# A two-block network on one core: the second block reordered up to its attention

**Profile.** How to read it: one execution, slowest core, us unless ns; L and a number is a source line. 1 busy time by engine, 2 the same in 40 slices (tenths; PEclk the granted TensorE clock), 3 DMA queues, 4 the chain that set the end, 5 groups by cost and what they waited for, 6 DMA issues and landing times.

```text
span 2047.3 us, 28946 instructions
## 1 busy us (share of the span) xinstructions
PE 1711.4 (84%) x10051; PEld 1465.9 (72%) x10051; DVE 1185.3 (58%) x1640; ACT 880.5 (43%) x1444; POOL 1161.4 (57%) x482
## 2 busy tenths in 40 slices
PE   2874796999999975699999985998959798677878
PEld 2653356999999974588888865996748654477877
DVE  6687302999300048888888877944972472245453
ACT  2233103555555579944555433436423251132332
POOL 0568004799978830088888865854924300165666
PEclk9897977999999999999999996988976799789889
DMA  7673213455555530055555552533413202333543
GB/s 271 223 261 131 83 63 132 157 177 169 184 174 185 184 102 0 0 170 192 192 194 195 192 174 98 183 121 119 155 66 123 83 1 82 123 123 124 164 134 134
DMA packets 79490, 288.75 MB, mean 141 GB/s; under 512 B 8769, under 2 KB 9281, under 8 KB 79298
## 3 DMA queue, kind: packets, MB, share of 16 engines
q1 hardware_dynamic: 78160, 283.51, 41.4%
q10 hardware_dynamic: 1266, 4.36, 0.6%
HBM read 285.75 MB, written 2.10 MB: 141 GB/s over the span
## 4 chain that ended last, share of the span: by engine, by line
PE 68%; DVE 13%; ACT 7%; POOL 4%; issue 3%; DMA 3%; ACTq 1%; SPq 0%; DVEq 0%; POOLq 0%
PE PS L322 19%; PE PS L323 18%; PE PS L324 18%; PE PS L320 6%; POOL low L1637 4%; ACT X L968 4%; DMA ring<-in_stream 2%; DVE region L1476 2%; PE PS L412 1%; DVE region L1470 1%; ACT high L808 1%; PE PS L475 1%; PE PS L731 1%; DVE hTl L1121 1%; PE PS L704 1%
## 5 line engine op out<-in xcount | busy, mean ns | idle before, releaser
L1637 POOL TENSOR_TENSOR low<-ring,high 128x1024 fp32r<-128x1024 f32 x448 | 1119.2, 2514 | 867.9 <-ACT high L808 867.8
L808 ACT ACTIVATE high<-ring 128x1024 fp32r<-128x1024 f32 x448 | 471.0, 1057 | 484.9 <-PE PS L324 375.5
L322 PE MATMUL PS<-hTh,high 128*128 128x256 f32 (+1 forms) x1728 | 500.5, 290 | 72.4 <-POOL low L1637 36.7
L323 PE MATMUL PS<-hTl,high 128*128 128x256 f32 (+1 forms) x1728 | 498.2, 288 | 0.0
L324 PE MATMUL PS<-hTh,low 128*128 128x256 f32 (+1 forms) x1728 | 497.6, 288 | 0.0
L322 PE MATMUL PS<-high,hTh 128*128 128x512 f32 (+1 forms) x960 | 382.8, 399 | 50.7 <-POOL low L1637 30.6
L322 PEld LDWEIGHTS PS<-hTh,high 128*128 128x128 f32 (+1 forms) x1728 | 331.6, 192 | 75.5 <-DVE hTl L1121 35.5
L323 PE MATMUL PS<-low,hTh 128*128 128x512 f32 (+1 forms) x960 | 379.1, 395 | 0.0
L324 PE MATMUL PS<-high,hTl 128*128 128x512 f32 (+1 forms) x960 | 378.5, 394 | 0.0
L323 PEld LDWEIGHTS PS<-hTl,high 128*128 128x128 f32 (+1 forms) x1728 | 331.4, 192 | 0.0
L324 PEld LDWEIGHTS PS<-hTh,low 128*128 128x128 f32 (+1 forms) x1728 | 330.9, 192 | 0.0
(11 more groups left out here) (251 smaller groups left out, 1592.3 us busy)
## 6 DMA issues: line engine op xcount, KB each, us to landing
ring<-in_stream SPq DMA_DIRECT2D x536, 512.0 KB, 3.3
X<-in_x SPq DMA_DIRECT2D x1, 1024.0 KB, 4.9
region<-in_band ACTq DMA_DIRECT2D x1, 1024.0 KB
result<-X ACTq DMA_DIRECT2D x1, 1024.0 KB, 6.4
X<-result ACTq DMA_DIRECT2D x1, 1024.0 KB, 5.4
result<-X SPq DMA_DIRECT2D x1, 1024.0 KB, 4.0
region<-in_skeys ACTq DMA_DIRECT2D x1, 512.0 KB
region<-in_consts ACTq DMA_DIRECT2D x1, 352.0 KB, 2.8
```

What stands on the lines that cost most here:

```text
L322: pe.matmul(out_, sh, mh, start=start, stop=False, **kw)
L323: pe.matmul(out_, sh, ml, start=False, stop=False, **kw)
L808: act.activation(high[:, b % RING, :], ring[:, b % RING, :], ACT.Copy).then_inc(rounded[b % RING], 1)
L1637: pool.tensor_tensor(low[:, b % RING, :], ring[:, b % RING, :], high[:, b % RING, :].bitcast(F32), ALU.subtract).then_inc(left[b % RING], 1)
```

**Starting point.**

| | before |
|---|---|
| measured, median of 3 runs | 2046.76 us |
| the profiled execution's own time | 2049.1 us |
| its span in the trace | 2047.3 us |
| mean granted TensorE clock | 0.913 |
| busy: PE (TensorE) / VectorE / ScalarE / GpSimd | 1711.4 / 1185.3 / 880.5 / 1161.4 us |
| chain of waits: PE / VectorE / ScalarE / GpSimd | 68% / 13% / 7% / 4% |

**Task.**

```python
h = rms_norm_2(x, norm1_g)
proj = h @ w_in                                   # widths 1344 (rx), 1344 (rgate), 1024 (q), 6 x 256, 48, 2 x 1024
rx = causal_dwconv(rx, rnn_conv_w, rnn_conv_b)    # 4 taps
r = sigmoid(blockwise(rx, w_a) + b_a)             # 16 blocks of 84 x 84
i = sigmoid(blockwise(rx, w_x) + b_x)
log_a = 8.0 * r * log_sigmoid(lam)                # the decay
u = sqrt(-expm1(2.0 * log_a)) * (i * rx)
hr = scan(h = exp(log_a) * h + u)                 # over the tokens
y_rnn = (hr * gelu(rgate)) @ w_rnn_out
# nsa: q, k normed; k, v compressed by a small matrix product and gelu; softmax over 15
# compressed keys; then two attentions; gates = sigmoid of 48 columns
x = x + (sigmoid(mg_rnn) * y_rnn + sigmoid(mg_attn) * nsa(...) @ w_attn_out) @ w_out
```

**Patch.** The recurrent gates move between `r15` and `r16`, in banks 4 to 7 of PSUM, with their weights laid out as four quarters of four blocks each. The convolution reads its block from PSUM, not from a copy in SBUF. The decay's constants, which depend on weights alone, are computed in the first microseconds of the kernel, between the blocks `ada0` and `ada1`. The decay itself is an exponential on ScalarE during `r16` to `r31`, in place of tanh, add, reciprocal and scale; multiplications, square root and scan go in four parts of four blocks. Gelu of the recurrent gate goes behind `z0` and `z1`. `q2`, `k2` and `c2` are turned among `z5` to `z8`, and the steps of the compressed keys stand among `ro0` to `ro3`. Semaphores of the turnings are merged.

```diff
+            def recurrent_gates():
+                for n in range(RB):
+                    q = n // 4
+                    if n % 4 == 0:
+                        wait_loaded(pe, "rgate", q)
...
+                    pe.wait_ge(sem("conv_done"), n + 1)
+                    if n >= 4:
+                        pe.wait_ge(sem("rgate_kept"), 2 * (n - 3))
+                    for k in range(2):
+                        last = pe.matmul(PS[0:RW, 4 + n % 4, k * S:(k + 1) * S], w[:, k, n % 4, :],
+                                         XC[0:RW, n, :], start=True, stop=True)
...
             for i in range(2 * RB):
-                if i >= 4:
-                    pe.wait_ge(sem("r_kept"), i - 3)
+                if i == RB:
+                    recurrent_gates()
+                if 4 <= i < RB + 4:
+                    pe.wait_ge(sem("conv_done"), i - 3)
+                elif i >= RB + 4:
+                    pe.wait_ge(sem("r_kept"), i - RB - 3)
...
-            pe.wait_ge(sem("z2_kept"), 2 * Z2B)
-
-            pe.wait_ge(sem("rec_out"), 1)
-
+            for i in range(6):
+                z2(i)
             transposes("q2", N2, "n2_filled", 1)
-            pe.wait_ge(sem("q2_kept"), KC)
+            z2(6)
+            pe.wait_ge(sem("turned_kept"), kept_by("q2", KC))
             transposes("k2", N2, "n2_filled", 2)
-            pe.wait_ge(sem("k2_kept"), KC)
+            z2(7)
+            pe.wait_ge(sem("turned_kept"), kept_by("k2", KC))
             transposes("c2", N2, "n2_filled", 3)
-            pe.wait_ge(sem("c2_kept"), 2 * KC)
+            z2(8)
+            pe.wait_ge(sem("turned_kept"), kept_by("c2", 2 * KC))
...
+            ro(0)
             pe.wait_ge(sem("hidden_kept"), 3)
...
+            ro(1)
             pe.wait_ge(sem("kcmp_normed"), 1)
...
+            ro(2)
             pe.wait_ge(sem("kcmp_kept"), 1)
...
+            ro(3)
+            transposes("pz", PZ, "cmp_probs", 1)
+            pe.wait_ge(sem("turned_kept"), kept_by("pz", KC))
             pe.wait_ge(sem("rec_gated"), 4)
...
+            def decay(n):
+                act.activation(RX[0:RW, n, :], RT[0:RW, n, :], ACT.Exp,
+                               scale=sp[0:RW, 6, n:n + 1]).then_inc(sem("decay_exp"), 1)
...
+            for i in range(RB, 2 * RB):
+                name, q = f"r{i // QUARTERS}", i % QUARTERS
+                wait_product(name, q)
+                act.activation(RGT[0:RW, i - RB, :], PS[0:RW, i % 4, 0:S], ACT.Copy).then_inc(sem("r_kept"), 1)
+                k = i - RB
+                if k < 6:
+                    for n in range(3 * k, min(3 * k + 3, RB)):
+                        decay(n)
+                elif k < 12:
+                    for n in range(3 * (k - 6), min(3 * (k - 6) + 3, RB)):
+                        root(n)
+                else:
+                    j = k - 12
+                    act.wait_ge(sem("tanh_done"), RB)
+                    act.wait_ge(sem("xc_used"), j + 1)
+                    act.activation(four(XC, j), four(RT, j), ACT.Sqrt).then_inc(sem("root_tanh"), 1)
...
+            for i in range(2, 6):
+                z2(i)
+            act.activation(NSG[:, :, :], NSG[:, :, :], ACT.Sigmoid)
+            act.wait_ge(sem("z2_kept"), 10)
             act.wait_ge(sem("rec_out"), 1)
...
             for n in range(RB):
-                dve.wait_ge(sem("r_kept"), n + 1)
-                link(dve.tensor_scalar(XC[0:RW, n, :], RX[0:RW, n, :], col("cw", 3 * RB + n, RW), col("cb", n, RW),
+                wait_used(dve, f"r{n // QUARTERS}", n % QUARTERS)
+                link(dve.tensor_scalar(XC[0:RW, n, :], PS[0:RW, n % 4, 0:S], col("cw", 3 * RB + n, RW), col("cb", n, RW),
                                        ALU.mult, ALU.add))
                 for k in (1, 2, 3):
-                    ins = dve.scalar_tensor_tensor(XC[0:RW, n, k:S], RX[0:RW, n, 0:S - k],
+                    ins = dve.scalar_tensor_tensor(XC[0:RW, n, k:S], PS[0:RW, n % 4, 0:S - k],
...
-            link(dve.tensor_scalar(flat(RX), flat(RT), 1.0, None, ALU.add))
-            link(dve.reciprocal(flat(RX), flat(RX)))
-            dve.wait_ge(sem("root_tanh"), 1)
-            link(dve.tensor_tensor(flat(XC), flat(XC), flat(RX), ALU.mult))
-            link(dve.scalar_tensor_tensor(flat(IT), flat(XC), 2.0, flat(IT), ALU.mult, ALU.mult))
-            link(dve.tensor_scalar(flat(RT), flat(RX), 2.0, -1.0, ALU.mult, ALU.add))
-            for n in range(RB):
-                ins = dve.tensor_tensor_scan(XC[0:RW, n, :], RT[0:RW, n, :], IT[0:RW, n, :], 0.0, ALU.mult, ALU.add)
+            for j in range(4):
+                link(dve.scalar_tensor_tensor(four(IT, j), four(RX, j), 1.0, four(IT, j), ALU.add, ALU.mult))
+                dve.wait_ge(sem("root_tanh"), j + 1)
+                link(dve.tensor_tensor(four(IT, j), four(IT, j), four(XC, j), ALU.mult))
+                for n in range(4 * j, 4 * j + 4):
+                    ins = dve.tensor_tensor_scan(XC[0:RW, n, :], RX[0:RW, n, :], IT[0:RW, n, :], 0.0, ALU.mult, ALU.add)
```

More of the change, by code:

```diff
@@ L92, in plan @@
     order += [f"u{m}" for m in range(U_BLOCKS)] + [f"v{m}" for m in range(U_BLOCKS)]
-    order += [f"r{i}" for i in range(R_BLOCKS)] + ["z0", "z1", "rgate"] + [f"z{i}" for i in range(2, Z2B)]
+    order += [f"r{i}" for i in range(R_BLOCKS // 2)] + ["rgate"] + [f"r{i}" for i in range(R_BLOCKS // 2, R_BLOCKS)]
+    order += [f"z{i}" for i in range(Z2B)]
     order += ["cmp"] + [f"ro{i}" for i in range(4)] + ["ao0", "ao1", "oo0", "oo1"]
@@ L162, in build_program @@
         adaT = sb("adaT", [P, 48])
+        sp = sb("sp", [P, 8, RB])
         tiny = sb("tiny", [P, 64])
@@ L245, in build_program @@
         IT = take(RB, S)
-        sp = take(8, RB)
         M2 = XN2
@@ L326, in build_program, with turned_by, kept_by @@
         hT = Pair((hTh[:, :, :], hTl[:, :, :]))
+        TURNS = ("n1", "qk1", "m1", "n2", "n3", "q2", "k2", "c2", "pz", "m2", "n4")
+        def turned_by(tag, n):
+            return KC // 2 * TURNS.index(tag) + n
+        def kept_by(tag, n):
+            i = TURNS.index(tag)
+            return KC * (i + (i > TURNS.index("c2"))) + n
         normed1 = Z[:, 0, 0:KC * S].rearrange("p (c s) -> p c s", c=KC)
@@ L414, in transposes @@
                     if c % 2:
-                        last.then_inc(sem(f"{tag}_turned"), 1)
+                        last.then_inc(sem("turned"), 1)
             def ada(j):
@@ L685, in z2 @@
             def z2(i):
-                if i < 2:
-                    pe.wait_ge(sem("r_kept"), 2 * RB + T)
-                else:
+                if i == 1:
+                    pe.wait_ge(sem("r_kept"), RB + T)
+                elif i >= 2:
                     pe.wait_ge(sem("z2_kept"), 2 * (i - 1))
                 token_major(f"z{i}", hT, lambda t, o: 4 + (2 * i + t) % 4)
[L692 to L698, removed]
-            for n in range(RB):
[L700 to L711, removed]
+            for i in range(6):
                 z2(i)
-            pe.wait_ge(sem("z2_kept"), 2 * Z2B)
-            pe.wait_ge(sem("rec_out"), 1)
             transposes("q2", N2, "n2_filled", 1)
-            pe.wait_ge(sem("q2_kept"), KC)
+            z2(6)
+            pe.wait_ge(sem("turned_kept"), kept_by("q2", KC))
             transposes("k2", N2, "n2_filled", 2)
-            pe.wait_ge(sem("k2_kept"), KC)
+            z2(7)
+            pe.wait_ge(sem("turned_kept"), kept_by("k2", KC))
             transposes("c2", N2, "n2_filled", 3)
-            pe.wait_ge(sem("c2_kept"), 2 * KC)
+            z2(8)
+            pe.wait_ge(sem("turned_kept"), kept_by("c2", 2 * KC))
             for q in range(QUARTERS):
@@ L737, in _, with ro @@
                 free_slot("cmp", q, last)
-            for i in range(4):
+            def ro(i):
                 pe.wait_ge(sem("fours_split"), i + 1)
@@ L833, in keep_turned @@
                 for c in range(KC // 2):
-                    act.wait_ge(sem(f"{tag}_turned"), c // 2 + 1)
+                    act.wait_ge(sem("turned"), turned_by(tag, c // 2 + 1))
                     kw = {}
@@ L1007, in _ @@
             keep_turned("n3", normed2, lambda c: col("n1", c))
[L1009 to L1014, removed]
+            for i in range(RB):
+                ahead(f"r{i // QUARTERS}", i % QUARTERS)
@@ new lines, in _ @@
+            act.wait_ge(sem("decay_ready"), 1)
+            for n in range(RB):
+                if n % 4 == 3:
+                    wait_used(act, "rgate", n // 4)
+                else:
+                    act.wait_ge(sem("rgate_done"), n + 1 - n // 4)
+                act.activation(RT[0:RW, n, :], PS[0:RW, 4 + n % 4, 0:S], ACT.Sigmoid,
+                               bias=col("ba", n, RW)).then_inc(sem("rgate_kept"), 1)
+                act.activation(IT[0:RW, n, :], PS[0:RW, 4 + n % 4, S:2 * S], ACT.Sigmoid,
+                               bias=col("bx", n, RW)).then_inc(sem("rgate_kept"), 1)
+                if n % 4 == 3 and n >= 7:
+                    ahead("rgate", n // 4)
@@ new lines, in _, with root, four @@
```

(112 more changed lines are left out.)

38 lines of the change are left out of this document (19 added, 19 removed).

**Estimate beforehand.** From input norm to attention (1230 to 1637 us) TensorE bounds the time where fed, elsewhere VectorE's serial recurrence and softmax steps. Gains of 8, 20 and 32 us gave 2046.8 - 60 = 1987 us, range 1965 to 2015.

**Effect.** Faster: a run takes 2.8% less time than it did.

The changed kernel took 1990.37 us, the median of four runs (1979.42 to 1994.15), against 2046.97 us before: a ratio of 0.9715, with a 95% interval from 0.9673 to 0.9756. That is 56.6 us less. Its runs span 14.7 us (those of the kernel before 5.3 us here and up to 13.8 us beside later runs), so single differences under 7 us are read from the traces by stage and not from the medians. The profiled execution has a span of 1986.5 us and a mean granted clock of 0.931 (before 0.913).

The account below looks back on a forecast made before the run.

Parts of the forecast that it names:

- the first term: Second block's input: moving the decay constants to the start removes about 12 us there, costs perhaps 4 us; gain 8 us.
- The second term: Gates' end to z8, some 25 us lost: reciprocal goes, scan hides, gates cost 3 to 5 us more; gain 20 us.
- the scan hides under these blocks: Recurrence: the scan was to hide under r16 to z3; part of the 20 us gain for the z blocks.
- 3 to 5 us more for the gates: Recurrent gates: paced by two sigmoids a block, they were to cost about 3 to 5 us more than before.
- The third term: Behind z8: z6 to z8 cover k2 and c2, ro0 to ro3 cover the key norm and softmax; gain 32 us.
- the wait for q2 stays at about 13 us: Turning of q2: its wait of about 13 us stays, since its squares still follow z5.
- stay wholly at its low clock: Compression, behind z8: it was forecast to stay at its low clock; no separate size given.
- the convolution keeping up: r0 to r15: convolution from PSUM should cost 2.0 us a block, below TensorE's 2.8 us a block.
- old price of 5.75 us a block: Slower case: convolution makes r0 to r15 92, not 46 us; start chain and softmax exposed; 2057 us; chance of slower 0.05.

**Why the total was right, and two of its steps were not.**

The change took 56.6 us off a kernel of 2047.0 us (ratio 0.9715, 0.9673 to 0.9756), for two reasons, both of order. The recurrent gates, with ScalarE's serial work and the recurrence behind them, no longer stand among the z blocks (the products of 512 columns): with them put back there the kernel took 2022.9 us, 32.5 us more than the changed one. And blocks of products now stand between the turnings of q, k and c and between the steps of the compressed keys: with these taken out it took 2021.3 us, 31.0 us more than the changed kernel and 25.0 us less than the kernel before. So the fillers earned 31.0 us, and all the rest of the change 25.0. By the traces the first undoing costs more than 25.0 for two reasons: it put the new exponentials into ScalarE's serial piece (19.3 us in place of the 11.3 of the kernel before), and the turning of q, which now comes ahead of three z blocks, then waited for the recurrence (21.9 us in place of 13.0).

The prediction said 1987 us, within 3.4 us of the measured 1990.4. Its sum was three terms: 8 us for moving the decay's constants, 20 us for the z blocks, 32 us for the stretch behind z8. That the sum came so near is partly luck: the first term was 6 to 8 us too much and the second 3 to 5 us too little, since the two together measured 25.0. Point by point:

**The first term, "Gain 8 us", failed: the move gained nothing that could be measured.** With the constants put back in their old place the kernel took 1988.9 us, against 1990.4. The prediction counted 12 us at the second block's input and 4 us lost at the start. The loss at the start was as forecast: the first product of the first block came at 58.6 us in place of 53.4, and at 54.5 with the constants taken away again. The gain at the input was 6.5 us (28.0 to 21.5 us from the norm to the first product), not 12, so that some 2 us are left, which the scatter hides. Something else had moved into the time that came free. GpSimd takes the lower parts (the remainders of the rounded weights) of the first four quarters of the recurrent blocks there, whatever VectorE does. Before, they slowed the tiny operations of the chain. The 0.87 us that the prediction took for the price of each is a mean of two prices: of the six operations in that mean, two took 2.27 us, about the 2.3 us of one of GpSimd's subtractions, and four took 0.17.

```profile
1236.41 2.27 DVE L1438 TENSOR_TENSOR region<-region 84x16 f32<-84x16 f32 x1
...
1245.60 0.17 DVE L1438 TENSOR_TENSOR region<-region 84x16 f32<-84x16 f32 x1
```

After, GpSimd's work fell on the split of the input, whose four operations took 11.4 us in place of 3.8. With GpSimd held back until the split was done, the split took 3.8 us again, and the first product came 16.4 us behind the norm. The step of the prediction that fell is that removing VectorE's chain would bring the whole of its length: it had itself been stretched by GpSimd, and the conflict passed to the next work in line.

The Trainium skill's page "SBUF — State Buffer", in the section "SBUF: two separate sides", says that VectorE and GpSimd share a pair of SBUF ports under an exclusive lock, which a VectorE operation needs when it has two inputs in SBUF or runs in a two-port mode, and that whoever comes second waits for the other's whole instruction. The traces agree: the same subtraction of 128x1024 elements took 3.24 us beside GpSimd and 1.22 us alone.

**The second term, "Gain 20 us" for the z blocks, was near in size and wrong in its mechanism.** The prediction laid the loss to the reciprocal of 25.7 us. With the reciprocal put back in the new order the kernel took 1992.7 us, the same as without it; and with the gates put back among the z blocks it lost 32.5 us though it had no large reciprocal. The trace of the kernel before already held the answer: two paths led to the turning of q there, and they ended 1.2 us apart.

The first path is TensorE's, through the z blocks. These are ScalarE's instructions, in order of time, behind the last gate:

```profile
1408.43 0.45 ACT L1032 ACTIVATE region<-PS,cols 84x256 f32<-84x256 f32 x1
1408.79 0.46 ACT L1034 ACTIVATE region<-PS,cols 84x256 f32<-84x256 f32 x1
1409.14 6.49 ACT L1038 ACTIVATE region<-region 84x256 f32<-84x256 f32 x16
1415.65 1.28 ACT L1042 ACT_TABLE_LOAD   x1
1416.94 3.62 ACT L1042 ACTIVATE region<-region 84x4096 f32<-84x4096 f32 x1
1420.47 3.88 ACT L808 ACTIVATE high<-ring 128x1024 fp32r<-128x1024 f32 x4
```

For 12 us ScalarE rounded no weights, and TensorE starved behind it. Its waits for lower parts come to 13.0 us in five pieces. The first three, 3.5, 2.6 and 3.1 us, end at 1424.0 us with the first quarter that was rounded behind this piece.

```profile
PE PS L322 <- POOL low L1637: 13.0, 5, 3.5
```

The reciprocal ran at the same time and was taken for the cause, but GpSimd's lower parts beneath it took 2.38 us each, no more than the 2.40 us of others. This is their group in the kernel before from 1418 to 1444 us, under the reciprocal:

```profile
L1637 POOL TENSOR_TENSOR low<-ring,high 128x1024 fp32r<-128x1024 f32 x9 | 21.3, 2382 | 7.8 <-ACT high L808 7.8
```

What did slow GpSimd were VectorE's whole-tile multiplications, one ahead of the reciprocal and two behind it. These are the lower parts beside them (start, length):

```profile
1409.70 6.54 POOL L1637 TENSOR_TENSOR low<-ring,high 128x1024 fp32r<-128x1024 f32 x1
...
1445.27 6.58 POOL L1637 TENSOR_TENSOR low<-ring,high 128x1024 fp32r<-128x1024 f32 x1
...
1451.81 6.52 POOL L1637 TENSOR_TENSOR low<-ring,high 128x1024 fp32r<-128x1024 f32 x1
```

TensorE's last two waits, 0.4 and 3.4 us, end with the second and the third of them. In all the z blocks lost some 21 us: from z0 to the end of z8 it is 136.6 us, of which the gates took 14.0, and with the fillers taken out the nine blocks took 101.6 us in one piece. What the 13.0 us of waits leave of this fell where the granted clock was lower (0.67 from 1420 to 1430 us).

By the Trainium skill ("SBUF — State Buffer", "Who interferes with whom") a VectorE operation with at most one input in SBUF and no two-port mode does not contend with GpSimd; the reciprocal behaves as such a one here.

The second path is the recurrence, and the chain of waits runs through it: from the last gates through tanh, the reciprocal, the multiplications and the scan (39.6 us; 14 of its 16 pieces took 2.7 to 2.8 us beside GpSimd, the other two 0.66). These are pieces of the chain in the kernel before (start, length):

```profile
1418.43 25.76 DVE region L1470
...
1474.14 25.92 DVE region L1476 x11
...
1500.09 4.43 DVE region L1479
...
1504.60 1.06 ACT region L1050
```

The recurrence ended at 1504.5 us, and z8 had been put away by 1503.4. So the reciprocal did lie on the path that ended last, but, as an estimate from these times, shortening it alone could bring no more than about 1.2 us, and quicker z blocks alone nothing. Moving the gates ahead of r16 shortened both paths. The exponentials and tanh are now dealt out three to a block, and the roots one to a block, among r16 to r31 (the second half of the recurrent blocks), with a weight's rounding between, and TensorE waits nowhere from r16 to z5. The recurrence is done at 1407.9 us, some 35 us ahead of the end of z5 at 1443.2; that the scan hides under these blocks the prediction had right. Its 3 to 5 us more for the gates did not come: they took 14.0 us in either place. What the term should have named is the place of the gates, with the dealing out of ScalarE's work.

**The third term, "Gain 32 us" behind z8, was right, in mechanism and size.** Without the fillers the kernel took 31.0 us more, and TensorE's waits of 11.3, 4.7, 4.0, 2.8 and 2.2 us came back. The forecast that the wait for q2 stays at about 13 us held: it is 13.0 us in the changed kernel. The compression did not stay wholly at its low clock, as the prediction had it: it took 23.7 us in place of 27.3, since with z8 right in front of it its first products, from 1498.7 to 1502.5 us, ran at the full clock.

**The condition, "the convolution keeping up", held.** From PSUM it cost 0.54 + 3 x 0.48 = 1.97 us a block, to the forecast's 2.0. But much less hung on it than the prediction feared: with the convolution read from SBUF again the kernel took 1997.0 us, 6.6 us more. Its "old price of 5.75 us a block" is a mean of operations of 0.40 to 0.48 us and of 2.5 to 2.7 us, and the long ones come only while GpSimd works. With the gates, whose weights are not split, behind r15, GpSimd had no work from 1292.4 to 1308.8 us of that run, and a block took 1.87 us.

What stays open: no run takes the place of the gates and the dealing out of ScalarE's work apart, and none puts back the whole-tile multiplications by themselves. Holding GpSimd back until the input was split brought 10.2 us by the medians, where the stage accounts for 5.1, of which the recurrent blocks gave 1.8 back; whether the rest is scatter was not tried.

**What to carry to other kernels.**

When an engine that feeds another (here ScalarE, which rounds every weight) also has a long piece of its own work, look for the piece in its list of instructions before blaming the long operation that runs beside it. With the gates back among the z blocks, ScalarE's piece of 19.3 us was followed by a wait of 18.1 us on TensorE; dealt out among the feeding steps it cost no wait that the trace shows. Look also at every path that ends at the same point: where two end 1.2 us apart, as here, shortening one of them brings next to nothing. Work taken off an engine brings its time in the trace only if that time was its own: compare it with the same operation elsewhere, and not by a mean, which can mix two prices; if it was stretched by a neighbour, ask what the neighbour will stretch next. Independent products put between two steps of a serial chain were worth their waits one for one.

**What the runs showed of the hardware.**

- VectorE's small operations between SBUF tiles had two prices, one alone and one beside GpSimd's subtractions of 2.3 to 2.5 us. Operations of 84x16 elements took 0.17 or 2.27 us. The scan of 84x256 took 0.66 to 0.69 or 2.7 to 2.8 us: 14 of 16 pieces took the longer time in the kernel before, 5 of 16 in the changed one.
- A convolution step of 84x255 elements with its block in PSUM took 0.47 to 0.48 us, all 48 of them, with GpSimd at work. With both tensors in SBUF, 30 of 48 took 0.48 us in the kernel before, and 18 took 2.5 to 2.7.
- A reciprocal of 84x4096 elements took 25.7 us, 6.3 ns an element, and did not slow GpSimd (2.38 us a subtraction). Multiplications of 84x4096 elements did (6.5 to 6.6 us).
- Products of 24 columns (the gates of the attention, behind r31) came with a lower granted clock though TensorE was busy throughout: 1.00, 0.80 and 0.52 in the three stretches of 10 us from 1350 to 1380 us of the changed kernel, with TensorE at 10.0 of 10 us in each. The lower of the two levels is 1.2 GHz; the clock was back at 1.00 from 1380 us, within the first z block.
